# A hybrid streaming block on 8 cores: the head's activations scaled on VectorE, two more warm-ups, the last chunk's relu one piece later, and the last three weight pieces taken half by half

## The chip, the cores and the metric

The kernel runs on all 8 cores of one Trainium2 chip. Each core computes 128 of the 1024 rows and streams the whole set of weights through its own memory; the cores don't talk to each other. The metric is device time in microseconds of the slowest core. The engines are TensorE (PE, with PEld for its weight loads), VectorE (DVE), ScalarE (ACT), GpSimd (POOL) and SyncE (SP), which here only issues DMAs.

## The reference

One block of a residual stream x (1024 rows of 1024): a norm, a projection to four 512-wide parts (h, b, c, v), a gated short convolution over three rows and a causal pooling over 2, 4, 8 and 16 rows, an output projection, a second norm, a squared-ReLU MLP with 4096 hidden columns, and a last norm.

```
xn = rmsnorm(x, norm_mix_g)
proj = xn @ w_in                                  # h, b, c, v, each 512 wide
y = concat(b * conv3(c * h), pool(v) @ pool_w * pool_scale)
x = x + y @ w_out
hid = square(relu(rmsnorm(x, norm_mlp_g) @ w_ff1))    # 4096 wide
x = x + hid @ w_ff2
return rmsnorm(x, norm_final_g)
```

## The kernel before

Weights arrive in 51 pieces, each of one to four blocks of 128x512 float32 (1 MB for a piece of four blocks). SP loads them in order into the ring `raw` (32 blocks), as far ahead as the ring and twelve landing semaphores allow: from piece 12 on a load waits for `w_lo_ready`, VectorE's count of pieces that it has finished.

Float32 products are made of three products of a reduced float32. So each piece n is split: ScalarE copies it to `w_hi` (`split_hi`, L370), VectorE subtracts to get `w_lo` (`split_lo`, L488), and TensorE makes three passes over its blocks in `products` (L734): activations hi by weights hi, then hi by lo and lo by hi, in one or the other order. The last piece's `w_lo` is made by GpSimd (L353). Activations are split in the same way: `xt_hi` (ScalarE, L379) and `xt_lo` (VectorE, L499) are the eight 128x128 blocks of the transposed input; `hid_hi`, `hid_lo` those of the hidden activations (tile names left_hi, left_lo).

Every engine runs its own list in the order written, and semaphores join the lists. The order around a piece is set by small tables of lags: "after the split of piece FF1_END[c] + lag". The MLP goes in 8 chunks of 512 hidden columns. For a chunk c: two pieces of w_ff1 (the second is FF1_END[c]), a relu on ScalarE (L458), relu times the sum on VectorE (L618, `hid`), four transposes on TensorE (L770), hid_hi (L463) and hid_lo (L622), and two pieces of w_ff2, a chunk later.

The end of the stream, with L for FF1_END[7]: L+1 and L+2 are the w_ff2 pieces of chunk 6 (columns 0 to 511 and 512 to 1023), L+3 is that of chunk 7 for columns 0 to 511, and L+4, L+5, L+6 (two, one and one block) are those of chunk 7 for columns 512 to 1023. These last three are multiplied by `last_products` (L748) in 256-wide halves, which the code calls quarters, in banks 0 and 2. Behind them VectorE adds (L638), ScalarE and VectorE sum squares, a chain of one-column operations gives `final_rstd` (L642 to L662), VectorE scales the upper 512 columns (L665) and ScalarE the lower 512 (L477), and SP and ScalarE each issue one 256 KB store.

At the front, the first DMA (`head`) brings constants, blocks 0 and 1 of the transposed input and piece 0; a later one (`x_t_rest`) the other six blocks. TensorE multiplies `ones` in `warm_up` until the first piece is there. The first two pieces also need `halo_t`, made by GpSimd (L323) from a copy of ScalarE.

Of the kernel before, what the change touches and what calls it, by code (L numbers as in the profile page):

```python
# [22 lines left out]
KB = D // P  # L23
JB = WIDE // P
NH = D // WIDE
# [45 lines left out]
RELU_LAG = [2] + [3] * (CHUNKS - 3) + [2, 1]  # L71
SQUARE_LAG = [1] + [2] * (CHUNKS - 2) + [1]
TRANSPOSE_LAG = [1] + [2] * (CHUNKS - 2) + [1]
# [26 lines left out]
WARM_UPS = 10  # L100
# [26 lines left out]
def build(nc):  # L127
# [14 lines left out]
    with ExitStack() as ctx:  # L142
# [55 lines left out]
        xt_hi_ready, xt_ready = sem("xt_hi_ready"), sem("xt_ready")  # L198
# [83 lines left out]
        def _(sp):  # L282
# [20 lines left out]
            sp.wait_ge(scaled, 1)  # L303
            sp.dma_start(out[:, wide(1)], result[:, wide(1)]).then_inc(stored, 16)
            sp.wait_ge(stored, 16 * NH)
# [56 lines left out]
        def _(act):  # L362
# [9 lines left out]
            def activations_hi(norm, blocks):  # L372
                gain_at = (COL_GAIN_MIX, COL_GAIN_MLP)[norm]
                for k in blocks:
                    if norm == 0:
                        act.wait_ge(raw_landed[0] if k < PAIR else x_t_rest_landed, 16)
                    elif k % PAIR == 0:
                        act.wait_ge(x_transposed, k // PAIR + 1)
                    nc.scalar.activation(xt_hi[:, k, :], transposed_block(norm, k), ACT.Copy,  # L379
                                         scale=cols[:, gain_at + k:gain_at + k + 1]).then_inc(xt_hi_ready, 1)  # L380
# [4 lines left out]
            activations_hi(0, range(PAIR))  # L385
# [97 lines left out]
        def _(dve):  # L483
# [7 lines left out]
            def activations_lo(norm, blocks):  # L491
                gain_at = (COL_GAIN_MIX, COL_GAIN_MLP)[norm]
                for k in blocks:
                    if norm == 0:
                        dve.wait_ge(xt_hi_ready, k + 1)
                    elif k % PAIR == 0:

                        dve.wait_ge(xt_hi_ready, KB + k + PAIR)
# [32 lines left out]
            nc.vector.memset(ones[:, :], 1.0).then_inc(ones_ready, 1)  # L531
            activations_lo(0, range(PAIR))
            split_lo(0)
# [102 lines left out]
            for i, at in enumerate(QUARTERS):  # L636
# [28 lines left out]
            nc.vector.scalar_tensor_tensor(result[:, wide(1)], x[:, wide(1)], final_rstd[:, :], gain[:, wide(1)],  # L665
                                           ALU.mult, ALU.mult).then_inc(scaled, 1)

        @block.tensor
        def _(pe):
# [31 lines left out]
            def wait_activations(p, kk, lo):  # L701

                norm = {"v": 0, "ff1": 1}.get(p.kind)
                if norm is not None and p.c == 0:
                    pe.wait_ge(xt_ready if lo else xt_hi_ready, KB * norm + p.k0 + kk + 1)
# [9 lines left out]
            def products(n, middle=None, at=0):  # L715
# [4 lines left out]
                fresh = p.kind == "out" or p.kind == "ff1" and p.c == 0 or p.kind == "ff2" and p.n == 0  # L720
# [17 lines left out]
            def last_products(n):  # L738

                p = PIECES[n]  # L740
                pe.wait_ge(w_hi_ready, n + 1)
                for q in range(len(QUARTERS)):
                    for i in range(3 * p.nk):
                        kk, step = i % p.nk, i // p.nk
                        if step == 2 and kk == 0:
                            wait_lo(n)
                        at = split_block(n, kk, q * QUARTER, QUARTER)
                        done = nc.tensor.matmul(psum[BANK_LAST[q]][:, 0:QUARTER], block_of(p, kk)[step == 1],  # L748
                                                (w_lo if step == 2 else w_hi)[:, at], start=p.k0 == 0 and i == 0,
                                                stop=p.k0 + p.nk == JB and i == 3 * p.nk - 1)  # L750
                    if p.k0 + p.nk == JB:
                        done.then_inc(quarter_done, 1)
                    elif q == len(QUARTERS) - 1:
                        done.then_inc(piece_done, 1)
# [81 lines left out]
            for n in range(2, len(PIECES)):  # L836
# [19 lines left out]
                elif p.kind == "ff2" and p.c == CHUNKS - 1 and p.n == NH - 1:  # L856
                    last_products(n)
# [13 lines left out]
                for c in range(CHUNKS):  # L871
# [63 lines left out]
```

## Time and profile before

| what | value |
|---|---|
| median of 2 runs | 163.67 us (163.65 to 163.69) |
| profiled execution, device time | 163.82 us |
| its span on the slowest core (core 6) | 162.3 us |
| spans of the other cores | 160.0 to 161.6 us |
| mean granted TensorE clock of the cores | 0.986 to 0.996 |
| busy in the span, PE / DVE / ACT / POOL | 92% / 79% / 69% / 7% |
| moved by DMA | 47.92 MB, mean 295 GB/s |

The span runs from the first to the last instruction of a core; 1.5 us of the device time lie around it. All times below are of core 6 in the profiled execution. Busy time of TensorE is not its work at peak, since matmuls overlap and their ends are modelled; the distance between starts tells its pace.

### The profile page before, as it was taken

The page shows a single profiled execution, that of the slowest core. Times are in us where ns is not written, and L with a number is a line of the kernel's source. Part 1 is how long each engine was busy: PE and PEld are TensorE (multiplying, and loading weights), DVE is VectorE, ACT ScalarE, POOL GpSimd, SP SyncE. Part 2 cuts the span into 40 slices and gives each one's busy share as a digit, 9 for nine tenths or more (in the row PEclk, how much of TensorE's full clock was granted, in tenths as well). Part 3 has the DMA queues.
Part 4 walks back from the last instruction along what each step waited for, and adds up shares of the span by engine and source line. Part 5 has one row for each costly group of instructions (what it writes and reads, how often), then busy time and mean ns, then how long its engine had stood idle before and what let it go on. Part 6 is the DMA issues. An engine that isn't in the chain of part 4 may idle for free.

```text
span 162.3 us, 2361 instructions; the slowest of 8 cores (160.0 to 162.3 us)
## 1 busy us (share of the span) xinstructions
PE 150.1 (92%) x696; PEld 120.8 (74%) x696; DVE 128.9 (79%) x128; ACT 111.7 (69%) x119; POOL 12.1 (7%) x26
## 2 busy tenths in 40 slices
PE   6896999999999999999999999999999999989930
PEld 6664888788888887888888888878877868867820
DVE  0457753878988889999998876999897898798951
ACT  3558539599898758696865757797578577669031
POOL 4183005000000000000000000000000000000330
PEclk9999999999999999999999999999999999999997
DMA  3899999999999999999999999999999999971003
GB/s 105 244 290 337 316 305 369 347 311 337 335 366 317 335 349 353 321 335 341 321 335 325 353 327 327 364 329 333 341 335 333 335 343 353 304 263 45 0 0 129
DMA packets 8043, 47.92 MB, mean 295 GB/s; under 512 B 928, under 2 KB 928, under 8 KB 3040
## 3 DMA queue, kind: packets, MB, share of 16 engines
q1 hardware_dynamic: 7888, 47.52, 88.0%
q10 hardware_dynamic: 144, 0.26, 0.4%
q8 instruction: 6, 0.10, 0.3%
q14 instruction: 5, 0.04, 0.1%
HBM read 47.25 MB, written 0.52 MB: 294 GB/s over the span
## 4 chain that ended last, share of the span: by engine, by line
DMA 40%; PE 39%; DVE 8%; issue 6%; ACT 4%; SPq 1%; DVEq 0%; ACTq 0%
DMA raw<-weights 35%; PE bank L734 27%; DVE w_lo L488 6%; DMA raw<-x_t_rest 5%; PE bank L764 3%; PE bank L761 3%; ACT w_hi L370 2%; PE bank L748 2%; PE bank L770 1%; ACT xt_hi L379 1%; ACT mixer L458 1%; PE bank L798 1%; PE bank L806 1%; PE bank L795 1%; PE bank L826 1%
## 5 line engine op out<-in xcount | busy, mean ns | idle before, releaser
L488 DVE TENSOR_TENSOR w_lo<-raw,w_hi 128x2048 fp32r<-128x2048 f32 (+2 forms) x50 | 100.5, 2024 | 13.7 <-ACT w_hi L370 12.8
L370 ACT ACTIVATE w_hi<-raw 128x2048 fp32r<-128x2048 f32 (+2 forms) x51 | 85.3, 1680 | 25.8 <-DMA raw<-weights 24.8
L734 PE MATMUL bank<-w_hi,xt_hi 128*128 128x512 f32 x96 | 28.0, 404 | 1.9 <-ACT w_hi L370 1.9
L734 PE MATMUL bank<-w_lo,xt_hi 128*128 128x512 f32 x96 | 27.3, 396 | 0.2 <-DVE w_lo L488 0.2
L734 PE MATMUL bank<-w_hi,xt_lo 128*128 128x512 f32 x96 | 26.6, 391 | 0.0
L734 PE MATMUL bank<-w_lo,left_hi 128*128 128x512 f32 x76 | 21.0, 397 | 1.7 <-DVE w_lo L488 1.7
L734 PEld LDWEIGHTS bank<-w_lo,xt_hi 128*128 128x128 f32 x96 | 17.6, 188 | 5.9 <-issue 2.5
L734 PEld LDWEIGHTS bank<-w_hi,xt_hi 128*128 128x128 f32 x96 | 17.1, 188 | 6.0 <-issue 3.1
L734 PEld LDWEIGHTS bank<-w_hi,xt_lo 128*128 128x128 f32 x96 | 18.0, 188 | 3.9
L734 PE MATMUL bank<-w_hi,left_hi 128*128 128x512 f32 x76 | 20.5, 392 | 0.0
L734 PE MATMUL bank<-w_hi,left_lo 128*128 128x512 f32 x76 | 20.5, 391 | 0.0
L734 PEld LDWEIGHTS bank<-w_lo,left_hi 128*128 128x128 f32 x76 | 13.8, 188 | 6.1 <-issue 3.6
L734 PEld LDWEIGHTS bank<-w_hi,left_hi 128*128 128x128 f32 x76 | 14.1, 188 | 3.2 <-issue 0.3
L734 PEld LDWEIGHTS bank<-w_hi,left_lo 128*128 128x128 f32 x76 | 14.2, 188 | 3.0
L353 POOL TENSOR_TENSOR w_lo<-raw,w_hi 128x512 fp32r<-128x512 f32 x1 | 1.3, 1297 | 121.9 <-ACT w_hi L370 121.9
L618 DVE TENSOR_TENSOR hid<-bank,mixer 128x512 f32<-128x512 f32 x8 | 5.5, 687 | 3.2 <-ACT mixer L458 3.2
L761 PE MATMUL bank<-w_hi,halo_t 128*128 128x512 f32 x24 | 7.3, 394 | 0.0
L764 PE MATMUL bank<-w_lo,halo_t 128*128 128x512 f32 x24 | 7.3, 391 | 0.0
L499 DVE SCALAR_TENSOR_TENSOR xt_lo<-raw,xt_hi 128x128 fp32r<-128x128 f32 x8 | 2.5, 368 | 4.8 <-ACT xt_hi L379 4.8
L458 ACT ACTIVATE mixer<-bank 128x512 f32<-128x512 f32 x8 | 4.7, 586 | 2.4 <-PE bank L734 2.4
L776 PE MATMUL bank<-ones 128*128 128x128 f32 x20 | 4.6, 428 | 1.5 <-DVE ones L531 1.5
L622 DVE TENSOR_TENSOR left_lo<-bank,left_hi 128x512 fp32r<-128x512 f32 x8 | 5.5, 683 | 0.0
(100 smaller groups left out, 102.0 us busy)
## 6 DMA issues: line engine op xcount, KB each, us to landing
raw<-weights SPq DMA_DIRECT2D x39, 1024.0 KB, 19.5
raw<-weights SPq DMA_DIRECT2D x8, 512.0 KB, 12.1
raw<-weights SPq DMA_DIRECT2D x3, 256.0 KB, 18.9
raw<-head SPq DMA_DIRECT2D x1, 480.0 KB, 3.9
raw<-x_t_rest SPq DMA_DIRECT2D x1, 384.0 KB, 8.5
pool_map_head_sb<-pool_map_head SPq DMA_DIRECT2D x1, 288.0 KB, 17.3
out<-mixer ACTq DMA_DIRECT2D x1, 256.0 KB, 2.5
out<-mixer SPq DMA_DIRECT2D x1, 256.0 KB, 2.8
```

The source lines that it names most:

```text
L370: nc.scalar.activation(w_hi[:, in_split(n)], raw[:, in_raw(n)], ACT.Copy).then_inc(w_hi_ready, 1)
L379: nc.scalar.activation(xt_hi[:, k, :], transposed_block(norm, k), ACT.Copy, scale=cols[:, gain_at + k:gain_at + k + 1]).then_inc(xt_hi_rea ...
L458: nc.scalar.activation(relu[c % 2], psum[BANK_FF1[c % 2]][:, :], ACT.Relu).then_inc(relu_ready, 1)
L488: nc.vector.tensor_tensor(w_lo[:, in_split(n)], raw[:, in_raw(n)], w_hi[:, in_split(n)].bitcast(F32), ALU.subtract).then_inc(w_lo_ready, 1)
L499: nc.vector.scalar_tensor_tensor(xt_lo[:, k, :], transposed_block(norm, k), cols[:, gain_at + k:gain_at + k + 1], xt_hi[:, k, :].bitcast(F32),
L618: nc.vector.tensor_tensor(hid[:, c % 2, :], psum[BANK_FF1[c % 2]][:, :], relu[c % 2], ALU.mult).then_inc(hid_ready, 1)
L622: nc.vector.tensor_tensor(hid_lo[:, c % 2, :, :], by_block(psum[BANK_HID[c % 2]][:, :]), hid_hi[:, c % 2, :, :].bitcast(F32), ALU.subtract ...
L734: done = nc.tensor.matmul(target(p), stationary, moving, start=first and i == 0, stop=last and i == 3 * p.nk - 1)
L748: done = nc.tensor.matmul(psum[BANK_LAST[q]][:, 0:QUARTER], block_of(p, kk)[step == 1], (w_lo if step == 2 else w_hi)[:, at], start=p.k0 = ...
L761: nc.tensor.matmul(psum[BANK_HALO[p.kind]][:, :], halo_t[:, p.k0 + kk, :], w_hi[:, split_block(n, kk)], start=first and kk == 0, stop=False)
L764: done = nc.tensor.matmul(psum[BANK_HALO[p.kind]][:, :], halo_t[:, p.k0 + kk, :], w_lo[:, split_block(n, kk)], start=False, stop=last and ...
L776: nc.tensor.matmul(psum[BANK_WARM][:, 0:P], ones[:, :], ones[:, :], start=True, stop=True)
```

## The change

Four edits:

- Front: `xt_hi` of blocks 0 and 1 is made by VectorE (`tensor_scalar_mul`, two 128x128 operations) and no more by ScalarE, and is counted on a semaphore of its own. VectorE makes `w_lo` of piece 0 ahead of the two `xt_lo`, and TensorE takes the weights-lo pass of piece 0 before the activations-lo pass.
- Twelve warm-up matmuls in place of ten.
- Chunk 7: the relu on ScalarE comes behind the split of L+2, not of L+1; the product on VectorE behind the `w_lo` of L+2, not of L+1; and TensorE transposes inside piece L+2, ahead of its third pass, and not before that piece.
- End: `last_products` runs over all of L+4, L+5 and L+6 for the first 256 columns, and then for the other 256. VectorE's last scaling is two 256-wide operations, and SP stores each of them, 128 KB at a time. GpSimd makes `w_lo` of L+6 as before.

```diff
-RELU_LAG = [2] + [3] * (CHUNKS - 3) + [2, 1]
-SQUARE_LAG = [1] + [2] * (CHUNKS - 2) + [1]
-TRANSPOSE_LAG = [1] + [2] * (CHUNKS - 2) + [1]
+LAST_PIECES = range(FF2_END[CHUNKS - 1][0] + 1, len(PIECES))
+
+RELU_LAG = [2] + [3] * (CHUNKS - 3) + [2, 2]
+SQUARE_LAG = [1] + [2] * (CHUNKS - 1)
+TRANSPOSE_LAG = [1] + [2] * (CHUNKS - 2)
 HIDDEN_HI_LAG = [4] + [5] * (CHUNKS - 2) + [3]
...
-WARM_UPS = 10
+WARM_UPS = 12
...
                 load(n)
-            sp.wait_ge(scaled, 1)
-            sp.dma_start(out[:, wide(1)], result[:, wide(1)]).then_inc(stored, 16)
-            sp.wait_ge(stored, 16 * NH)
+            for i, at in enumerate(QUARTERS):
+                sp.wait_ge(scaled, i + 1)
+                sp.dma_start(out[:, at], result[:, at]).then_inc(stored, 16)
+            sp.wait_ge(stored, 16 * (1 + len(QUARTERS)))
...
                     if norm == 0:
-                        act.wait_ge(raw_landed[0] if k < PAIR else x_t_rest_landed, 16)
+                        act.wait_ge(x_t_rest_landed, 16)
                     elif k % PAIR == 0:
...
-            activations_hi(0, range(PAIR))
             split_hi(0)
...
                 for k in blocks:
-                    if norm == 0:
-                        dve.wait_ge(xt_hi_ready, k + 1)
+                    if norm == 0 and k < PAIR:
+                        dve.wait_ge(first_xt_hi_ready, k + 1)
+                    elif norm == 0:
+                        dve.wait_ge(xt_hi_ready, k + 1 - PAIR)
                     elif k % PAIR == 0:
-                        dve.wait_ge(xt_hi_ready, KB + k + PAIR)
+                        dve.wait_ge(xt_hi_ready, KB + k)
                     nc.vector.scalar_tensor_tensor(xt_lo[:, k, :], transposed_block(norm, k),
...
             nc.vector.memset(ones[:, :], 1.0).then_inc(ones_ready, 1)
+            dve.wait_ge(raw_landed[0], 16)
+            for k in range(PAIR):
+                nc.vector.tensor_scalar_mul(xt_hi[:, k, :], x_t(k),
+                                            cols[:, COL_GAIN_MIX + k:COL_GAIN_MIX + k + 1]).then_inc(first_xt_hi_ready, 1)
+            split_lo(0)
             activations_lo(0, range(PAIR))
-            split_lo(0)
             split_lo(1)
...
             dve.wait_ge(gain_ready, 1)
-            nc.vector.scalar_tensor_tensor(result[:, wide(1)], x[:, wide(1)], final_rstd[:, :], gain[:, wide(1)],
-                                           ALU.mult, ALU.mult).then_inc(scaled, 1)
+            for at in QUARTERS:
+                nc.vector.scalar_tensor_tensor(result[:, at], x[:, at], final_rstd[:, :], gain[:, at],
+                                               ALU.mult, ALU.mult).then_inc(scaled, 1)
...
                 if norm is not None and p.c == 0:
-                    pe.wait_ge(xt_ready if lo else xt_hi_ready, KB * norm + p.k0 + kk + 1)
+                    k = p.k0 + kk
+                    if lo:
+                        pe.wait_ge(xt_ready, KB * norm + k + 1)
+                    elif norm == 0 and k < PAIR:
+                        pe.wait_ge(first_xt_hi_ready, k + 1)
+                    else:
+                        pe.wait_ge(xt_hi_ready, KB * norm + k + 1 - PAIR)
                 if p.kind == "out" and p.n == 0:
...
-                fresh = p.kind == "out" or p.kind == "ff1" and p.c == 0 or p.kind == "ff2" and p.n == 0
+                fresh = n == 0 or p.kind == "out" or p.kind == "ff1" and p.c == 0 or p.kind == "ff2" and p.n == 0
                 passes = ["hi hi", "hi lo", "lo hi"] if fresh else ["hi hi", "lo hi", "hi lo"]
...
-            def last_products(n):
-
-                p = PIECES[n]
-                pe.wait_ge(w_hi_ready, n + 1)
+            def last_products():
+
                 for q in range(len(QUARTERS)):
-                    for i in range(3 * p.nk):
-                        kk, step = i % p.nk, i // p.nk
-                        if step == 2 and kk == 0:
-                            wait_lo(n)
-                        at = split_block(n, kk, q * QUARTER, QUARTER)
-                        done = nc.tensor.matmul(psum[BANK_LAST[q]][:, 0:QUARTER], block_of(p, kk)[step == 1],
-                                                (w_lo if step == 2 else w_hi)[:, at], start=p.k0 == 0 and i == 0,
-                                                stop=p.k0 + p.nk == JB and i == 3 * p.nk - 1)
-                    if p.k0 + p.nk == JB:
-                        done.then_inc(quarter_done, 1)
-                    elif q == len(QUARTERS) - 1:
-                        done.then_inc(piece_done, 1)
+                    for n in LAST_PIECES:
+                        p = PIECES[n]
+                        pe.wait_ge(w_hi_ready, n + 1)
+                        for i in range(3 * p.nk):
+                            kk, step = i % p.nk, i // p.nk
+                            if step == 2 and kk == 0:
+                                wait_lo(n)
+                            at = split_block(n, kk, q * QUARTER, QUARTER)
+                            done = nc.tensor.matmul(psum[BANK_LAST[q]][:, 0:QUARTER], block_of(p, kk)[step == 1],
+                                                    (w_lo if step == 2 else w_hi)[:, at], start=p.k0 == 0 and i == 0,
+                                                    stop=p.k0 + p.nk == JB and i == 3 * p.nk - 1)
+                    done.then_inc(quarter_done, 1)
...
                     products(n, lambda: transpose_stream(1), 6).then_inc(piece_done, 1)
-                elif p.kind == "ff2" and p.c == CHUNKS - 1 and p.n == NH - 1:
-                    last_products(n)
+                elif n == FF1_END[CHUNKS - 1] + 2:
+                    products(n, lambda: transpose_hidden(CHUNKS - 1), 8).then_inc(piece_done, 1)
+                elif n >= LAST_PIECES.start:
+                    if n == LAST_PIECES.start:
+                        last_products()
                 elif p.kind in BANK_HALO:
...
                     transpose_blocks(BANK_Z, z_sb, z_transposed)
-                for c in range(CHUNKS):
+                for c in range(CHUNKS - 1):
                     if n == FF1_END[c] + TRANSPOSE_LAG[c]:
                         transpose_hidden(c)
```

Three places where engines wait show what moves. On VectorE at the front, before (raw is a landed piece, xt_hi and xt_lo the split input):

```order
L531 MEMSET ones 128x128
L499 SCALAR_TENSOR_TENSOR xt_lo<-raw,xt_hi 128x128 [waits xt_hi_ready] x2
L488 TENSOR_TENSOR w_lo<-raw,w_hi 128x512 [waits w_hi_ready] x2
L488 TENSOR_TENSOR w_lo<-raw,w_hi 128x1024 [waits w_hi_ready]
L499 SCALAR_TENSOR_TENSOR xt_lo<-raw,xt_hi 128x128 [waits xt_hi_ready] x6
```

and now:

```order
L535 MEMSET ones 128x128
L538 TENSOR_SCALAR xt_hi<-raw 128x128 [waits raw_landed0]
L538 TENSOR_SCALAR xt_hi<-raw 128x128
L490 TENSOR_TENSOR w_lo<-raw,w_hi 128x512 [waits w_hi_ready]
L503 SCALAR_TENSOR_TENSOR xt_lo<-raw,xt_hi 128x128 [waits first_xt_hi_ready] x2
L490 TENSOR_TENSOR w_lo<-raw,w_hi 128x512 [waits w_hi_ready]
L490 TENSOR_TENSOR w_lo<-raw,w_hi 128x1024 [waits w_hi_ready]
```

Two operations are new on VectorE, and the `w_lo` of piece 0 stands ahead of the two `xt_lo`.

On VectorE at the end of the stream, before, from the `w_lo` of L+1 on (the first row holds those of L-1, L and L+1; left_lo is hid_lo):

```order
L488 TENSOR_TENSOR w_lo<-raw,w_hi 128x2048 [waits w_hi_ready,piece_done] x3
L622 TENSOR_TENSOR left_lo<-bank,left_hi 128x512 [waits hid_hi_ready]
L618 TENSOR_TENSOR hid<-bank,mixer 128x512 [waits relu_ready]
L488 TENSOR_TENSOR w_lo<-raw,w_hi 128x2048 [waits w_hi_ready,piece_done] x2
L622 TENSOR_TENSOR left_lo<-bank,left_hi 128x512 [waits hid_hi_ready]
```

and now:

```order
L490 TENSOR_TENSOR w_lo<-raw,w_hi 128x2048 [waits w_hi_ready,piece_done] x3
L630 TENSOR_TENSOR left_lo<-bank,left_hi 128x512 [waits hid_hi_ready]
L490 TENSOR_TENSOR w_lo<-raw,w_hi 128x2048 [waits w_hi_ready,piece_done]
L626 TENSOR_TENSOR hid<-bank,mixer 128x512 [waits relu_ready]
L490 TENSOR_TENSOR w_lo<-raw,w_hi 128x2048 [waits w_hi_ready,piece_done]
L630 TENSOR_TENSOR left_lo<-bank,left_hi 128x512 [waits hid_hi_ready]
```

The product of chunk 7 has moved from ahead of the `w_lo` of L+2 to between those of L+2 and L+3.

On TensorE before, L+5 and the first half of L+6 (bank0 takes the first 256 columns, bank2 the others):

```order
L748 MATMUL bank0<-w_hi,left_hi 128x256 [waits w_hi_ready]
L748 MATMUL bank0<-w_hi,left_lo 128x256
L748 MATMUL bank0<-w_lo,left_hi 128x256 [waits w_lo_ready]
L748 MATMUL bank2<-w_hi,left_hi 128x256
L748 MATMUL bank2<-w_hi,left_lo 128x256
L748 MATMUL bank2<-w_lo,left_hi 128x256 [waits w_lo_ready]
L748 MATMUL bank0<-w_hi,left_hi 128x256 [waits w_hi_ready]
L748 MATMUL bank0<-w_hi,left_lo 128x256
L748 MATMUL bank0<-w_lo,left_hi 128x256 [waits last_w_lo_ready]
```

and now, the end of the first half, from L+5 on, and the start of the second with L+4:

```order
L764 MATMUL bank0<-w_hi,left_hi 128x256 [waits w_hi_ready]
L764 MATMUL bank0<-w_hi,left_lo 128x256
L764 MATMUL bank0<-w_lo,left_hi 128x256 [waits w_lo_ready]
L764 MATMUL bank0<-w_hi,left_hi 128x256 [waits w_hi_ready]
L764 MATMUL bank0<-w_hi,left_lo 128x256
L764 MATMUL bank0<-w_lo,left_hi 128x256 [waits last_w_lo_ready]
L764 MATMUL bank2<-w_hi,left_hi 128x256 [waits w_hi_ready]
L764 MATMUL bank2<-w_hi,left_hi 128x256
L764 MATMUL bank2<-w_hi,left_lo 128x256 x2
```

All of bank0 now comes ahead of all of bank2, and the `w_lo` of L+5 and L+6 are asked for earlier.

## Rows read from the trace of the kernel before

**Rows 1.** The page, part 4: the chain that ended last, by engine

```profile
DMA 40%; PE 39%; DVE 8%; issue 6%; ACT 4%; SPq 1%; DVEq 0%; ACTq 0%
```

**Rows 2.** Stretches: busy us (instructions) by engine, granted PE clock, DMA share, GB/s

```profile
120.00:140.00 20.00, 19.49 (x90) 15.56 (x89) 17.20 (x10) 13.73 (x10) 0.00 (x0) 1.00 1.01 341
```

**Rows 3.** Timeline, front: start us, us, instruction, [idle before <-releaser]

```profile
1.47 4.61 PE L776 MATMUL bank<-ones 128*128 128x128 f32 x20 [1.47 <-DVE ones L531]
...
5.10 0.69 ACT L379 ACTIVATE xt_hi<-raw 128x128 fp32r<-128x128 f32 x2 [2.19 <-DMA raw<-head]
...
5.61 0.64 DVE L499 SCALAR_TENSOR_TENSOR xt_lo<-raw,xt_hi 128x128 fp32r<-128x128 f32 x2 [4.28 <-ACT xt_hi L379]
5.70 0.61 ACT L370 ACTIVATE w_hi<-raw 128x512 fp32r<-128x512 f32 x1
6.41 0.69 DVE L488 TENSOR_TENSOR w_lo<-raw,w_hi 128x512 fp32r<-128x512 f32 x1 [0.17 <-ACT w_hi L370]
...
6.57 0.47 PE L734 MATMUL bank<-w_hi,xt_hi 128*128 128x512 f32 x1 [0.49 <-ACT w_hi L370]
...
6.91 0.63 ACT L370 ACTIVATE w_hi<-raw 128x512 fp32r<-128x512 f32 x1 [0.60 <-DMA raw<-weights]
...
7.88 0.77 POOL L323 TENSOR_TENSOR halo_t<-halo_scaled_t,halo_t 128x128 fp32r<-128x128 f32 x1 [2.32 <-ACT halo_t L390]
...
11.03 1.86 ACT L379 ACTIVATE xt_hi<-raw 128x128 fp32r<-128x128 f32 x6 [1.39 <-DMA raw<-x_t_rest]
...
14.12 0.71 PE L734 MATMUL bank<-w_hi,xt_hi 128*128 128x512 f32 x2 [1.38 <-ACT w_hi L370]
```

**Rows 4.** The chain that ended last: start us, us, what

```profile
33.88 0.89 PE bank L795 x8
```

**Rows 5.** Timeline, ACT, DVE and PE around pieces L+1 to L+3

```profile
142.29 0.60 ACT L458 ACTIVATE mixer<-bank 128x512 f32<-128x512 f32 x1 [0.66 <-PE bank L734]
142.78 1.91 ACT L370 ACTIVATE w_hi<-raw 128x2048 fp32r<-128x2048 f32 x1
...
143.76 1.15 PE L734 MATMUL bank<-w_lo,left_hi 128*128 128x512 f32 x4 [0.71 <-DVE w_lo L488]
144.13 0.68 DVE L618 TENSOR_TENSOR hid<-bank,mixer 128x512 f32<-128x512 f32 x1
...
145.79 1.92 ACT L370 ACTIVATE w_hi<-raw 128x2048 fp32r<-128x2048 f32 x1 [1.10 <-DMA raw<-weights]
...
147.61 0.58 ACT L463 ACTIVATE left_hi<-bank 128x512 fp32r<-128x512 f32 x1
...
147.88 2.29 DVE L488 TENSOR_TENSOR w_lo<-raw,w_hi 128x2048 fp32r<-128x2048 f32 x1 [0.73 <-ACT w_hi L370]
...
150.32 1.17 PE L734 MATMUL bank<-w_lo,left_hi 128*128 128x512 f32 x4 [0.41 <-DVE w_lo L488]
```

**Rows 6.** Timeline, from the last splits to the last instruction

```profile
150.38 1.30 POOL L353 TENSOR_TENSOR w_lo<-raw,w_hi 128x512 fp32r<-128x512 f32 x1 [121.88 <-ACT w_hi L370]
...
151.35 2.01 DVE L488 TENSOR_TENSOR w_lo<-raw,w_hi 128x1024 fp32r<-128x1024 f32 x2
...
152.90 0.47 PE L748 MATMUL bank<-w_lo,left_hi 128*128 128x256 f32 x2
...
155.24 0.28 PE L748 MATMUL bank<-w_lo,left_hi 128*128 128x256 f32 x1
155.27 0.88 DVE L638 SCALAR_TENSOR_TENSOR x_rows<-bank,inv_mean,x_rows 128x256 f32<-128x256 f32 x2 [1.25 <-PE bank L748]
...
158.32 0.75 DVE L665 SCALAR_TENSOR_TENSOR mixer<-x_rows,final_rstd,mixer 128x512 f32<-128x512 f32 x1 [0.18 <-DVE final_rstd L662]
...
159.15 0.34 SPq L304 DMA_DIRECT2D out<-mixer  x1
```

**Rows 7.** The page, part 6: DMA issues, count, KB each, us to landing

```profile
out<-mixer SPq DMA_DIRECT2D x1, 256.0 KB, 2.8
```

**Rows 8.** Stretches, columns as in rows 2, while both stores move their data

```profile
160.50:161.00 0.50, 0.00 (x0) 0.00 (x0) 0.00 (x0) 0.00 (x0) 0.00 (x0) 0.50 1.09 422
```

More of the change, by code:

```diff
@@ L197, in build @@
         x_transposed = sem("x_transposed")
-        xt_hi_ready, xt_ready = sem("xt_hi_ready"), sem("xt_ready")
+        first_xt_hi_ready, xt_hi_ready, xt_ready = sem("first_xt_hi_ready"), sem("xt_hi_ready"), sem("xt_ready")
         halo_scaled, halo_hi_ready, halo_ready = sem("halo_scaled"), sem("halo_hi_ready"), sem("halo_ready")
```

## The prediction

> **What bounds the kernel now.** I read the chain that ended last first: by engine it is 40% DMA and 39% TensorE [rows 1], so two things bound together. The stretches say how. From 120 to 140 us TensorE is busy 19.49 of 20 us at a granted clock of 1.00 (the upper level, 2.4 GHz), while the DMA share is 1.01 at 341 GB/s [rows 2]; its 90 matmuls in that time give a pace of 0.22 us for one, 0.23 for the 512-wide ones. The middle of the kernel has no idle time that this change could take. All four edits lie in the first 15 us and the last 20 us, so those were read instruction by instruction: what each engine waits for just before it starts, and what the next engine waits for after that.
>
> At the front the waits that end last are landings. Piece 1's split starts at 6.91 us when its DMA lands, and ScalarE's six other `xt_hi` start at 11.03 us when `x_t_rest` lands; they take 1.86 us, and piece 3, with which TensorE goes on, starts at 14.12 us after 1.38 us idle [rows 3]. Everything TensorE does before 14.12 has a wait behind it.
>
> At the end the landing of L+3 releases ScalarE at 145.79 us (1.10 us idle). From it a straight line runs: split 1.92 us, `w_lo` 147.88 to 150.17, TensorE's second pass of L+3 at 150.32 after 0.41 us idle [rows 5]. Then come the last splits, 24 short matmuls, the add, the norm, the scaling and the store [rows 6]. A change has to touch that line, or what follows it, to count.
>
> **Front.** Removed from ScalarE: two `xt_hi` scalings, 0.69 us from 5.10, so the split of piece 0 starts at about 5.10 and not 5.70, and ends at 5.71. Added to VectorE: two `tensor_scalar` on 128x128, which no row shows; the nearest are its two `xt_lo` of the same shape, 0.64 us together [rows 3]. They read one tensor and not two, so between 0.3 and 0.64; I take 0.5, with both ends harmless. VectorE then has `xt_hi` from 5.1 to 5.6, `w_lo` of piece 0 (0.69 us) to 6.45, two `xt_lo` to 7.1, and is free before piece 1's `w_hi`, which ends at 6.91 + 0.63 = 7.54. So TensorE could begin piece 0 at about 5.97 and not 6.57. That is 0.6 us which nothing behind it can use: piece 1 waits for its landing, the halo products for GpSimd's tile at 7.88 + 0.77 = 8.65, the pieces behind for 14.12. Gain at the end 0. If the landing of `x_t_rest` were not there, all 0.6 would count; that is the bound.
>
> **Warm-ups.** 20 records (two for each matmul) span 4.61 us [rows 3], 0.23 us each. Eight records of the same width later take 0.89 us, 0.11 each [rows 4]. So the warm-ups ran at half the later pace, that of the lower of the two levels (1.2 GHz). Two more matmuls are 4 records, 0.92 us at that pace or 0.44 at the other: they end between 6.5 and 7.0 us and push piece 0 behind the 5.97 of above. From 7.0 its three products (0.23 us each) end at 7.7, beside piece 1, which is not split before 7.54 and not multiplied before about 7.8. Cost 0, hidden under piece 1's landing and then under the 8.65; with those gone it would be 0.4 to 1.0.
>
> **Relu, product and transposes of chunk 7.** ScalarE: the relu waited 0.66 us for TensorE's piece L at 142.29, and the split of L+2 began only behind it, at 142.78, with no wait for a landing [rows 5]. Now that split comes first. ScalarE is free at 141.6 (142.29 less the 0.66 idle), so it starts between 141.6 and 142.8 and ends between 143.5 and 144.7; the relu, 0.6 us, ends by 144.1 to 145.3, ahead of the landing at 145.79. VectorE: `hid` used to run at 144.13 for 0.68 us with the `w_lo` of L+2 behind. Now `w_lo` (2.29 us) runs from 144.2 at best or 144.8 at worst to 146.5 or 147.1, `hid` to 147.2 or 147.8, and both ends lie before 147.88, where the `w_lo` of L+3 starts anyway after 0.73 us idle. What is queued behind the moved wait is that `w_lo`, and it isn't touched. TensorE: L+1 ends at 143.76 + 8 x 0.23 = 145.6 as before; two passes of L+2 bring it to 147.5, where it now asks for `hid`, and waits 0 to 0.4 us. Transposes and third pass end at 148.9 to 149.3, the first pass of L+3 at 149.8 to 150.2, still before 150.32. `hid_hi`, at 147.61 before, comes at 148.2 to 148.6 instead; behind it on ScalarE stand the splits of L+4 to L+6, 2.1 us, so those end by 151.3 at the latest. VectorE wants L+4's at 151.35, GpSimd L+6's. Everything slips into the 0.41 us that TensorE waits for the `w_lo` of L+3. Gain 0, loss 0; the cover is 0.1 us thin in the worse case.
>
> **The last three pieces.** The first of the two adds started at 155.27 on the end of bank 0 (0.11 us behind it) and took 0.44, so the second was queued until 155.71, although bank 2 was done at 155.24 + 0.28 = 155.52 [rows 6]. With the halves split, bank 0 is done over a microsecond earlier and the second add starts 0.11 behind the last matmul: 0.08 us won. Against it, TensorE now asks for L+5's `w_lo` earlier. VectorE's two splits run from 151.35 to 153.36; TensorE is at L+4's third pass at 152.90 and, four matmuls of 0.12 us on (19 steps from 152.90 to 155.24), wants L+5's at 153.39, which it gets at 153.51 (the 0.15 us from 150.17 to 150.32 of rows 5). Cost 0.12. L+6's, by GpSimd from 150.38 to 151.68, or up to 1 us later now, is wanted at 153.9: hidden, by at least 1 us. Sum: +0.04. ScalarE's square of the first half also comes earlier, but VectorE's own square of the second half starts behind the second add as before and the norm needs both, so I count nothing for it.
>
> **The store.** One 512-wide scaling is 0.75 us, two 256-wide ones at 0.44 (the rate of the two adds) 0.88, overlapping a little: the second ends 0.09 later [rows 6]. By the row, the 256 KB store took 2.8 us from issue to landing [rows 7] while ScalarE's ran beside it. SP now issues the first 128 KB at about 158.9 and the second at 159.28. No row shows a 128 KB store: the upper bound is 2.8 us again; the two stores together moved 422 GB/s [rows 8], at which 128 KB are 0.31 us, so 2.5 if its own data are half, and 2.2 if ScalarE's are out of its way too. I take 2.5, which is nearest the row. Net +0.09 - 0.3 = -0.2, between +0.1 and -0.5.
>
> Two rules of the Trainium skill speak to this. Its page "DMA: Bandwidth & Descriptors", section on the anatomy of one DMA, gives every DMA a fixed cost of some 2.0 us and adds only bytes at 436 GB/s; by that 128 KB would land in 2.3 us (an estimate from the page) and the sum would be -0.4 and not -0.2. Its page "VectorE: DVE Perf Modes", section on the TRN2 errata, asks for tiles of 512 elements and more, since each instruction pays a fixed time; this speaks against halving the scaling, and the trace agrees with 0.88 beside 0.75 us.
>
> **The sum.** Front 0, warm-ups 0, chunk 7 0, last pieces +0.04, store -0.2: -0.17 us. The profiled execution took 163.82 us, 0.15 above the median of 163.67. Against the profile 163.65; against the median **163.5 us**.
>
> **Rivals.** First, the cover of chunk 7 fails (slower). Place: TensorE, in the middle of L+2, waiting for `hid`. If the split of L+2 starts later than 142.8 us, relu, `w_lo`, `hid` and transposes all shift with it; the point at which it costs is 0.1 us beyond that, for L+3's `w_lo` then starts after 147.88. At 0.5 us late the end moves by 0.4 and the result is about 164.0. For it: L+2's landing is not visible and L+3's is 145.79. Against: ScalarE found L+2 landed at 142.78.
>
> Second, the front counts (faster). If TensorE's early start moved something that the landings don't hold, up to 0.6 us would come on top: 162.9. Against it stands the wait on `x_t_rest`. Third, the store gains nothing, because the split halves queue as one: 163.8. Fourth, the change doesn't do what it says: the two halves of the last pieces stay tied by L+5's `w_lo`, more than 0.12 us; that is inside the third's size.
>
> **Chances and range.** Forecast (163.3 to 163.7) 0.55; third and fourth, 163.7 to 163.9, 0.2; cover fails, around 164.0, 0.12; front counts, around 162.9, 0.1; anything else 0.03. The slowest core also differs by landings from one execution to the next, which widens both ends a little. The range 162.9 to 164.2 leaves out less than 2 in 10. A change of over 2%, about what a measurement of this kernel can tell from none, would be 3.3 us; no case reaches it: faster 0.01, within 2% 0.98, slower 0.01.
>
> **What would show it.** Right: piece 3 still starts near 14.1 us after a wait for `w_hi`; ScalarE still waits for L+3's landing; the `w_lo` of L+3 starts right behind its `w_hi`; TensorE waits before L+3's second pass, and a little before L+5's third; the second add follows the last matmul by 0.11 us; the last 128 KB land in about 2.5 us. Wrong: TensorE starts the second pass of L+3 on `hid_hi` or the transposes, or piece 3 starts before 13.5 us.

## The result

| | before | after |
|---|---|---|
| median | 163.62 us (163.21 to 176.28, 13 runs) | 164.58 us (163.72 to 176.24, 14 runs) |
| ratio | | 1.0059, interval 1.0039 to 1.0079 |
| profiled execution | 163.82 us | 164.67 us |
| its slowest core | | core 2, span 163.1 us |

In some executions, whatever the kernel, the cores of one die ran at a lower granted clock and the time came out 11 us and more longer (the 176 us in the table); the ratios and differences leave these executions out, and the mean spans of the experiments leave such cores out.

The changed kernel is slower by 0.96 us (0.64 to 1.29). A second measurement on another chip gave 164.53 beside 163.68 us, ratio 1.0046 (1.0014 to 1.0078). The forecast was 163.5 and its range ended at 164.2. The prediction is wrong: the loss is small, 0.6%, but it is there, and the change was expected to do nothing or gain a little.

Views of the changed kernel, in the order of the rows before. First the chain that ended last, by engine:

```profile
DMA 41%; PE 34%; DVE 11%; ACT 6%; issue 4%; SPq 1%; DVEq 1%; ACTq 0%
```

VectorE's share has grown from 8% to 11% and TensorE's has fallen from 39% to 34% against [rows 1]. The stretches of core 2 (columns as in rows 2), middle and stores:

```profile
120.00:140.00 20.00, 19.33 (x89) 15.54 (x88) 16.98 (x10) 13.35 (x10) 0.00 (x0) 1.00 1.00 343
...
161.00:161.50 0.50, 0.00 (x0) 0.00 (x0) 0.00 (x0) 0.00 (x0) 0.00 (x0) 0.50 1.09 404
```

The middle is the same as [rows 2]: granted clock 1.00 (2.4 GHz), 343 GB/s beside 341. The stores move 404 GB/s beside the 422 of [rows 8]. Part 6 of the page, DMA issues, KB each, us to landing:

```profile
out<-mixer SPq DMA_DIRECT2D x2, 128.0 KB, 2.0
out<-mixer ACTq DMA_DIRECT2D x1, 256.0 KB, 2.2
```

The 2.0 us stand for two stores and are their middle. One by one (core 2):

```profile
L307 SPq DMA_DIRECT2D out<-mixer x2: 344/365/386, 160.0 to 160.4; - x2
...
DMA to landing us min/median/max: 1.7/2.0/2.4
```

The first landed after 1.7 us and the second, issued at 160.4 and the last thing that the core waits for, after 2.4: only with 2.4 does the span end 0.3 us behind the landing, as it did before. So against the 2.8 us of [rows 7] the last store is 0.4 us shorter, and it is issued 0.97 us after the scaling began instead of 0.83. On the eight cores the second store took 2.2 to 2.4 us; the one store before took 2.6 to 2.9.

The front of core 2, answering to [rows 3]:

```profile
1.48 5.46 PE L789 MATMUL bank<-ones 128*128 128x128 f32 x24 [1.48 <-DVE ones L535]
...
5.23 0.63 ACT L373 ACTIVATE w_hi<-raw 128x512 fp32r<-128x512 f32 x1 [2.32 <-DMA raw<-head]
5.25 0.72 DVE L538 TENSOR_SCALAR xt_hi<-raw 128x128 fp32r<-128x128 f32 x2 [3.92 <-DMA raw<-head]
...
6.59 0.77 PE L749 MATMUL bank<-w_hi,xt_hi 128*128 128x512 f32 x1
...
13.66 0.70 PE L749 MATMUL bank<-w_hi,xt_hi 128*128 128x512 f32 x2 [0.46 <-ACT w_hi L373]
```

The two `tensor_scalar` took 0.72 us. They end at 5.97, yet TensorE begins piece 0 at 6.59, 0.02 later than before, without a wait behind the warm-ups. Piece 3 waits for its `w_hi` as before.

From the landing of L+3 on, core 2, answering to [rows 5]:

```profile
144.20 0.58 ACT L460 ACTIVATE mixer<-bank 128x512 f32<-128x512 f32 x1
144.51 2.28 DVE L490 TENSOR_TENSOR w_lo<-raw,w_hi 128x2048 fp32r<-128x2048 f32 x1
...
146.08 1.92 ACT L373 ACTIVATE w_hi<-raw 128x2048 fp32r<-128x2048 f32 x1 [1.29 <-DMA raw<-weights]
146.71 0.68 DVE L626 TENSOR_TENSOR hid<-bank,mixer 128x512 f32<-128x512 f32 x1
...
147.87 0.60 PE L783 MATMUL bank<-ident,hid 128*128 128x128 f32 x4
148.16 2.29 DVE L490 TENSOR_TENSOR w_lo<-raw,w_hi 128x2048 fp32r<-128x2048 f32 x1 [0.78 <-ACT w_hi L373]
...
148.62 0.60 ACT L465 ACTIVATE left_hi<-bank 128x512 fp32r<-128x512 f32 x1 [0.62 <-PE bank L783]
149.11 2.09 ACT L373 ACTIVATE w_hi<-raw 128x1024 fp32r<-128x1024 f32 x3
...
150.60 1.16 PE L749 MATMUL bank<-w_lo,left_hi 128*128 128x512 f32 x4
...
151.40 1.29 POOL L356 TENSOR_TENSOR w_lo<-raw,w_hi 128x512 fp32r<-128x512 f32 x1 [123.31 <-ACT w_hi L373]
...
151.63 2.74 DVE L490 TENSOR_TENSOR w_lo<-raw,w_hi 128x1024 fp32r<-128x1024 f32 x2
...
153.92 0.47 PE L764 MATMUL bank<-w_lo,left_hi 128*128 128x256 f32 x2 [0.77 <-DVE w_lo L490]
...
156.39 0.28 PE L764 MATMUL bank<-w_lo,left_hi 128*128 128x256 f32 x1
156.77 0.48 DVE L646 SCALAR_TENSOR_TENSOR x_rows<-bank,inv_mean,x_rows 128x256 f32<-128x256 f32 x1 [0.95 <-PE bank L764]
...
159.43 0.88 DVE L674 SCALAR_TENSOR_TENSOR mixer<-x_rows,final_rstd,mixer 128x256 f32<-128x256 f32 x2 [0.18 <-DVE final_rstd L670]
```

Down to the second pass of L+3 nothing is lost on this core: it starts 4.52 us after the split that L+3's landing releases (146.08 to 150.60), and 4.53 us before (145.79 to 150.32). On the other cores it is 4.53 to 4.63, and 4.94 on core 6. The loss stands in the next rows. GpSimd's one `w_lo` ran from 150.38 before, 4.59 us after that split, and now runs 5.32 after it; in the old order VectorE joined it 0.33 us before it was done, in the new order it overlaps for 1.06 us. VectorE's last two `w_lo` take 2.74 us where they took 2.01 [rows 6], and TensorE waits 0.77 us for L+4's, where its row had no wait.

On core 3 the order is the other one:

```profile
150.04 2.90 DVE L490 TENSOR_TENSOR w_lo<-raw,w_hi 128x1024 fp32r<-128x1024 f32 x2
150.16 2.23 POOL L356 TENSOR_TENSOR w_lo<-raw,w_hi 128x512 fp32r<-128x512 f32 x1 [122.71 <-ACT w_hi L373]
...
153.09 0.36 PE L764 MATMUL bank<-w_lo,left_hi 128*128 128x256 f32 x1 [0.98 <-DVE w_lo L490]
```

VectorE was first, GpSimd's took 2.23 us instead of 1.29, and then VectorE's second one stood behind GpSimd's: 2.90 us for the two. L+4's `w_lo` was in time and L+5's was not, 0.98 us late.

So two engines that subtract beside each other exclude one another. The eight cores fit exclusion and not a shared pace. Where GpSimd was first (cores 1, 2, 4 and 7), its operation took its usual 1.29 to 1.30 us, and TensorE started L+4's third pass 1.22 or 1.23 us after its end, whether the two overlapped by 0.78 us or by 1.08. Where VectorE was first (cores 0, 3, 5 and 6; on core 5 the two starts are 0.02 us apart), GpSimd's ended 2.35 to 2.37 us after VectorE's start, although it began up to 0.42 us later, and TensorE started L+5's third pass 0.69 or 0.70 us after that end. With a shared pace the first one would be slowed too, and these distances would change with the overlap. On all eight cores of the kernel before the distance from GpSimd's end to L+4's third pass is the same 1.22 or 1.23 us, with 0.33 us of overlap: it already paid a little. The Trainium skill has this as a rule, on its page "SBUF — State Buffer", section "Who interferes with whom": a VectorE operation with both inputs in SBUF and a GpSimd operation that reads SBUF take turns at a shared pair of ports, whole instructions at a time, and the later of the two is blocked. Here `raw` and `w_hi` both lie in SBUF on both engines, and both orders of it are in the rows above.

**The measure used from here on** is the time from the start of L+3's split to the start of the last scaling ("the tail"), since landings shift everything ahead of it from core to core. Before: 145.79 to 158.32, 12.53 us, and 12.52 to 12.55 on all eight cores. Changed: 146.08 to 159.43, 13.35 us on core 2, 13.10 to 13.55 on the eight, mean 13.40: +0.86. From the start of the last scaling to the end of the span it was 3.86 us on average and is 3.60: −0.26, the store. Sum +0.60. In the second measurement the tail's mean was 13.32 and the last stretch 3.70, +0.78 and −0.16 against the same trace of before: +0.62, beside a mean core span that moved by +0.72 ± 0.11. The two stretches account for that within its error. The 0.96 us of the first measurement is the slowest core's, and what it has beyond the +0.60 wasn't separated.

### The profile page after: what moved, and what is told of

Read it like the earlier page. It is cut to its first block, busy times and chain, and to the rows that moved or that the text cites. A ratio compares the mean times of both kernels' runs of the same rounds, so it can differ in the third digit from the quotient of the medians.

```text
span 163.1 us, 2374 instructions; the slowest of 8 cores (160.3 to 163.1 us)
## 1 busy us (share of the span) xinstructions
PE 151.4 (93%) x700; PEld 121.8 (75%) x700; DVE 129.9 (80%) x131; ACT 111.4 (68%) x117; POOL 12.9 (8%) x26
## 4 chain that ended last, share of the span: by engine, by line
DMA 41%; PE 34%; DVE 11%; ACT 6%; issue 4%; SPq 1%; DVEq 1%; ACTq 0%
DMA raw<-weights 41%; PE bank L749 22%; DVE w_lo L490 9%; ACT w_hi L373 5%; PE bank L777 3%; PE bank L774 3%; PE bank L764 2%; PE bank L783 1%; DVE xt_lo L503 1%; PE bank L811 1%; PE bank L808 1%; PE bank L819 1%; PE bank L855 1%; SPq L288 1%; ACT xt_hi L382 1%
## 5 line engine op out<-in xcount | busy, mean ns | idle before, releaser
L789 PE MATMUL bank<-ones 128*128 128x128 f32 x24 | 5.5, 426 | 1.5 <-DVE ones L535 1.5
L789 PEld LDWEIGHTS bank<-ones 128*128 128x128 f32 x24 | 5.2, 332 | 1.4 <-issue 1.4
```

Of the source, the lines that this page charges most:

```text
L789: nc.tensor.matmul(psum[BANK_WARM][:, 0:P], ones[:, :], ones[:, :], start=True, stop=True)
```

## The experiments

For every experiment the mean span of the cores is compared, with its standard error where it matters, beside the kernel before on the same chip; experiments 9 to 12 also compare device times. All kernels compute the whole reference.

**1. The chunk-7 edit alone, on the kernel before.**

```diff
-RELU_LAG = [2] + [3] * (CHUNKS - 3) + [2, 1]
+RELU_LAG = [2] + [3] * (CHUNKS - 3) + [2, 2]
 (SQUARE_LAG and TRANSPOSE_LAG as in the change)
+                elif n == FF1_END[CHUNKS - 1] + 2:
+                    products(n, lambda: transpose_hidden(CHUNKS - 1), 8).then_inc(piece_done, 1)
-                for c in range(CHUNKS):
+                for c in range(CHUNKS - 1):
```

> The kernel before with one edit alone: chunk 7's relu, product and transposes one piece later. Theory (collision): the later transposes hold hid_hi back, ScalarE's splits of L+4 to L+6 come about 1 us later, GpSimd's w_lo of L+6 then runs beside VectorE's w_lo of L+4 and both touch the same memory, so VectorE's two last w_lo take 2.7 to 2.9 us together and not 2.0, and TensorE waits some 0.7 us before L+4's third pass (0.2 before). Time 0.6 to 0.8 us above the kernel before. Rival (thin cover): TensorE is late itself, its second pass of L+3 starts behind hid_hi and not behind w_lo, the two last w_lo stay at 2.0 us; same time lost elsewhere. Rival (other edits): no more than 0.2 us.

Measured: mean span +0.41 ± 0.13 us; tail 12.84 to 13.41, that is +0.3 to +0.9 (mean +0.6). VectorE's two `w_lo` took 2.31 to 2.91 us. Less than expected on the span, but the edit alone brings the collision. The ratio of device times, 1.0019 (0.9973 to 1.0066), can't tell it from none. Core 4:

```profile
152.21 1.29 POOL L353 TENSOR_TENSOR w_lo<-raw,w_hi 128x512 fp32r<-128x512 f32 x1 [124.52 <-ACT w_hi L370]
...
152.30 2.88 DVE L488 TENSOR_TENSOR w_lo<-raw,w_hi 128x1024 fp32r<-128x1024 f32 x2
...
154.72 0.47 PE L748 MATMUL bank<-w_lo,left_hi 128*128 128x256 f32 x2 [0.91 <-DVE w_lo L488]
```

Where VectorE comes first (core 2, GpSimd's at 2.19 us, tail 12.84) the price is only 0.3, with TensorE late at L+5 and not at L+4: in the old order TensorE has the six matmuls of L+4's second half to do before it wants L+5's `w_lo`, in the half-by-half order it hasn't. Six matmuls of 0.12 us are 0.7 us, and the changed kernel loses about 1.0 in the same pattern (tails 13.52 to 13.55).

**2. The front and the warm-ups alone.** Before, with `WARM_UPS = 12`, the first two `xt_hi` on VectorE and the fresh bank of piece 0.

> The kernel before with the front edits alone: xt_hi of blocks 0 and 1 on VectorE, pass order of piece 0, twelve warm-ups. Theory (collision): no part of the loss is here, within 0.15 us of the kernel before, piece 3 still starts on its landing near 14 us. Rival (front counts): the 0.4 us of the measured loss that the traces don't explain is made here, so 0.3 to 0.5 us slower.

Measured: mean span +0.01 us, tail 12.53 to 12.56. Nothing on the cores, as predicted. Its device time against the kernel before came out at a ratio of 1.0049 (1.0006 to 1.0092) all the same; see the last section.

**3. The end alone.** Before, with the last three pieces half by half and the last scaling and store in two:

```diff
-                    for i in range(3 * p.nk):
+                    for n in LAST_PIECES:
+                        for i in range(3 * p.nk):
...
-            sp.wait_ge(scaled, 1)
-            sp.dma_start(out[:, wide(1)], result[:, wide(1)]).then_inc(stored, 16)
+            for i, at in enumerate(QUARTERS):
+                sp.wait_ge(scaled, i + 1)
+                sp.dma_start(out[:, at], result[:, at]).then_inc(stored, 16)
```

> The kernel before with the end edits alone: last three pieces half by half, last scaling and SP's store in two. Theory (collision): w_lo of L+4 and L+5 stay at 2.0 us; the second add gains 0.1 us, L+5's earlier wait costs 0.1, the store lands in 2.0 us and not 2.8 but is issued later, net 0.3 us faster. Rival (end costs): the earlier waits for w_lo cost more than the store gives, 0 to 0.3 us slower.

Measured: mean span −0.10 ± 0.13 us; tail 12.62 to 12.64, +0.09 to +0.11, with the two `w_lo` at 2.01 us. With no more collision than in the kernel before, the half-by-half order costs the small wait for L+5's `w_lo` and little else (TensorE's time from L+4's third pass to its end went from 2.62 to 2.75 us), and the span fits with the store giving it back, though its error doesn't show it. The 2.0 us of the expectation is the middle of the two stores again; the last one took 2.2 to 2.5.

**4. The collision alone.** The kernel before, with GpSimd's last `w_lo` held back and nothing else:

```diff
+            pool.wait_ge(all_but_last_added, 1)
             pool.wait_ge(w_hi_ready, last + 1)
```

> The kernel before with one wait more: GpSimd starts its w_lo of L+6 only when VectorE has done its add of the last-but-one sum (L628), that is, at about 151.5 us and beside VectorE's w_lo of L+4. Nothing else is moved, and TensorE wants that w_lo only at about 155.0. Theory (collision): the two last w_lo of VectorE take 2.7 to 2.9 us and not 2.0, TensorE waits 0.7 us more before L+4's third pass, 0.6 to 0.8 us slower. Rival (no shared resource): w_lo stays at 2.0 us and the time is that of the kernel before.

Measured: mean span +0.26 ± 0.10, tail 12.84 to 12.85; the ratio of device times is 1.0019 (0.9973 to 1.0064), which can't tell it from none. Core 3:

```profile
152.02 2.91 DVE L489 TENSOR_TENSOR w_lo<-raw,w_hi 128x1024 fp32r<-128x1024 f32 x2
152.37 2.01 POOL L354 TENSOR_TENSOR w_lo<-raw,w_hi 128x512 fp32r<-128x512 f32 x1 [124.32 <-DVE x_rows L629]
...
153.38 0.47 PE L749 MATMUL bank<-w_lo,left_hi 128*128 128x256 f32 x2
...
155.08 0.35 PE L749 MATMUL bank<-w_lo,left_hi 128*128 128x256 f32 x1 [0.27 <-DVE w_lo L489]
```

Both durations are here with chunk 7 untouched: 2.91 for the two on VectorE, 2.01 on GpSimd. The place of the wait was expected wrongly. VectorE came first, so L+4's third pass ran without one, even 0.19 us sooner after L+3's split than before (6.92 instead of 7.11): in the kernel before GpSimd's operation still touches the start of L+4's `w_lo`. The loss came later, at L+5, and was 0.3 and not 0.6 to 0.8.

**5. The changed kernel with the chunk-7 edit undone.**

> The changed kernel with chunk 7's relu, product and transposes put back where they were; front and end edits stay. Theory (collision): from the start of L+3's split to the last scaling 12.63 us on every core (12.54 before, 13.1 to 13.6 changed), VectorE's last two w_lo 2.01 us; with the store's 0.3 us the time is 0.1 to 0.3 us below the kernel before. Rival (the front costs too): this stretch is as said, but L+3's landing comes later and the time is 0.3 us or more above the kernel before.

Measured: mean span 160.52 beside 160.49 us (± 0.12 each), tail 12.64 to 12.65, the two `w_lo` 2.01 or 2.02. The loss is gone with this one edit.

**6. The changed kernel with GpSimd's share given back to VectorE** (GpSimd's own subtraction is taken out):

```diff
-                if n < len(PIECES) - 1:
-                    split_lo(n)
+                split_lo(n)
...
-                if n == len(PIECES) - 1:
-                    pe.wait_ge(last_w_lo_ready, 1)
-                else:
-                    pe.wait_ge(w_lo_ready, n + 1)
+                pe.wait_ge(w_lo_ready, n + 1)
```

> The changed kernel, all of it, but with w_lo of L+6 made by VectorE behind that of L+5, and no more by GpSimd. Theory (collision): the three last w_lo take 0.56 us each block at most, 2.6 us in all, TensorE's third pass of L+4 starts 6.9 us after L+3's split (7.6 to 7.9 changed), the stretch to the last scaling is 12.6 to 12.7 us, and the time 0.1 to 0.3 us below the kernel before, 0.8 below the changed one. Rival (thin cover, late transposes): without GpSimd TensorE is as late as in the changed kernel, the stretch stays above 13.1.

Measured: mean span 160.50 beside 160.49 us, tail 12.67 to 12.70. Chunk 7 is late here too, and it costs nothing once only one engine subtracts. This is the run that tells the collision from "the later `hid_hi` delays the end by itself". TensorE starts L+4's third pass 6.92 us after L+3's split on three of the four cores (7.08 on the other), as in experiment 12, where chunk 7 is not late.

**7. The front again**, on another chip.

> The front edits alone once more, on another chip. Collision: time within 0.15 us of the kernel before, as its last stretch is unchanged (12.54). Rival (front counts): 0.3 us or more slower, and L+3's split starts later on all cores.

Measured: mean span 160.48 beside 160.49 us. No effect on the cores again.

**8. The kernel before, with the last scaling and store in two and L+6's `w_lo` on VectorE**, the parts that seemed to pay:

> The kernel before with two edits: last scaling and SP's store in two, and w_lo of L+6 on VectorE and not on GpSimd. Collision theory: even in the kernel before, GpSimd's w_lo touches the start of L+4's w_lo (7.11 us from L+3's split to L+4's third pass, 6.92 where GpSimd came later); so 6.92 here, the stretch 12.35, the store 0.3 faster: 0.4 to 0.5 us below the kernel before. Rival (only the store counts): 0.3 below, with the stretch at 12.54.

Measured: mean span −0.23 ± 0.16. The tail was 12.35 us on three cores, 0.18 shorter than before, and 12.73 on core 2, where ScalarE splits L+3 right behind L+2 without a wait and TensorE is later against that split.

**9. The changed kernel again**, with 10 to 12 on a third chip:

> The changed kernel itself once more, beside the kernel before on one chip, so that the spans of all cores of many executions stand side by side. Collision theory: stretch from L+3's split to the last scaling 13.1 to 13.6 us, store 0.3 faster, so mean core span 0.5 to 0.7 us above that of the kernel before. Rival (something more is lost elsewhere): 0.9 us or more.

Measured: 164.53 beside 163.68 us, ratio 1.0046 (1.0014 to 1.0078), mean span +0.72 ± 0.11, tail 12.88 to 13.58.

**10. The edit undone (as 5).**

> The changed kernel without the chunk 7 edit, again, on another chip. Collision theory: mean core span 0.1 to 0.3 us below the kernel before, 0.7 to 0.9 below the changed one. Rival (front or end cost the rest): above the kernel before.

Measured: 163.65 us, ratio 1.0002 (0.9979 to 1.0025), mean span −0.06, tail 12.62 to 12.64 on seven cores and 12.82 on core 6. Core 0:

```profile
149.53 1.30 POOL L356 TENSOR_TENSOR w_lo<-raw,w_hi 128x512 fp32r<-128x512 f32 x1 [122.43 <-ACT w_hi L373]
...
150.50 2.02 DVE L490 TENSOR_TENSOR w_lo<-raw,w_hi 128x1024 fp32r<-128x1024 f32 x2
...
152.06 0.47 PE L764 MATMUL bank<-w_lo,left_hi 128*128 128x256 f32 x2
```

On core 6 ScalarE split L+3 right behind L+2, without a wait, and GpSimd was done 0.03 us before VectorE began:

```profile
147.71 1.34 POOL L356 TENSOR_TENSOR w_lo<-raw,w_hi 128x512 fp32r<-128x512 f32 x1 [120.92 <-ACT w_hi L373]
...
149.08 1.82 DVE L490 TENSOR_TENSOR w_lo<-raw,w_hi 128x1024 fp32r<-128x1024 f32 x2
```

So 1.82 us is what VectorE's two take alone, and the 2.01 of the kernel before [rows 6] holds 0.19 us of waiting for GpSimd.

**11. GpSimd's share on VectorE (as 6).**

> The changed kernel with w_lo of L+6 on VectorE, again, on another chip. Collision theory: stretch 12.67, mean core span 0.1 to 0.2 us below the kernel before. Rival: as slow as the changed kernel.

Measured: ratio 0.9998 (0.9971 to 1.0025), mean span −0.02, tail 12.68 to 12.69. Core 1:

```profile
150.81 2.42 DVE L484 TENSOR_TENSOR w_lo<-raw,w_hi 128x1024 fp32r<-128x1024 f32 x3
...
152.17 0.47 PE L754 MATMUL bank<-w_lo,left_hi 128*128 128x256 f32 x2
```

All three last `w_lo` take 2.42 us on VectorE alone, less than the two took beside GpSimd (2.47 to 2.91 in the changed kernel's first trace). In 10 and 11 the whole loss goes, each by its own edit. Both were expected 0.1 to 0.3 us under the kernel before, and are level with it.

**12. As 8.**

> The kernel before with the last scaling and store in two and w_lo of L+6 on VectorE, again, on another chip. Collision theory: stretch 12.35, mean core span 0.4 to 0.5 us below the kernel before, the fastest of all. Rival: only the store counts, 0.3 below.

Measured: mean span −0.35 ± 0.09 us, tail 12.34 to 12.38, but device time 163.85 beside 163.68, ratio 1.0013 (0.9991 to 1.0036). The cores end sooner and the time doesn't show it. No version tried beats the kernel before.

## Why the prediction was wrong

**The step that failed** is in the part on the last three pieces: "L+6's, by GpSimd from 150.38 to 151.68, or up to 1 us later now, is wanted at 153.9: hidden, by at least 1 us." Its times were right, GpSimd's moved by 0.73 us on core 2 and its result was in time. But it only asks when the result is wanted. It doesn't ask what the operation runs beside. The 0.73 us took GpSimd's operation from just ahead of VectorE's last two to the midst of them, and the runs show what that costs: 0.86 us of tail with the collision, 0.08 to 0.11 without it (5, 10; 0.28 on one core of 10), and 0.13 to 0.16 with chunk 7 as late as in the change but no `w_lo` on GpSimd (6, 11). The same slip is in "Gain 0, loss 0" of the chunk-7 part, which counted the later splits only against the moment at which VectorE and GpSimd want them.

**The sum's terms.** Last pieces: predicted +0.04, measured +0.09 to +0.11 with the collision away (3) and +0.86 with it. The 0.86 isn't an error of the two small terms: the second add did follow the last matmul closely (156.39 + 0.28 to 156.77, 0.10 us), and in 3 TensorE came to L+5's `w_lo` 0.60 us after L+4's, 0.12 more than four matmuls, as summed. Store: predicted −0.2, measured −0.26 over the stretch from the scaling to the end, and −0.16 in the second measurement. The last 128 KB landed in 2.4 us, where 2.5 was taken. By the Trainium skill's "DMA: Bandwidth & Descriptors", section on the anatomy of one DMA, the estimate was 2.3 us. That section describes DMAs that GpSimd issues, and these are issued by SyncE; the last store agrees with it within 0.1 us, while the first, at 1.7 us, took less than the section's fixed part of 2.0 alone.

**What held.** The front and the warm-ups gave 0 in the spans of the cores (2, 7), under the landings that were named; the device time of 2 alone did rise, outside the spans (last section). The 24 records took 5.46 us, to 6.94, inside the bounds of 6.5 to 7.0. On chunk 7, the split of L+2 now goes first, the relu ends before L+3's landing, `hid` ends at 147.39, ahead of L+3's `w_lo`, and `hid_hi` starts 1.0 us later by the clock, 0.72 after taking out the landing (146.08 instead of 145.79). On core 2 TensorE still enters L+3's second pass on `w_lo` and not on the transposes.

**The rivals.** "The cover of chunk 7 fails" named the right edit and a loss, but the wrong place and mechanism: most cores lose nothing up to L+3's second pass. It did happen on one core of run 9: core 4 waited 0.40 us for `hid` and reached that pass 0.36 us late (4.88 us after the split), but little of it reached the end, with a tail of 13.58 beside 13.52 on the other cores where VectorE came first. The third and fourth, near 163.8, and the faster one are out. The case that came, a later operation meeting another engine's, was none of the rivals.

**It could have been read.** [Rows 6] hold the meeting itself: GpSimd's operation ends at 150.38 + 1.30 = 151.68, 0.33 us after VectorE's has started at 151.35, so the 2.01 us that the prediction took for VectorE's two was not their pace alone. The trace of before holds another meeting, at the front, where it costs nothing (core 6):

```profile
9.37 0.29 POOL L333 TENSOR_SCALAR_AFFINE_SELECT bands_sb<-bands_sb 128x128 f32<-128x128 f32 x1
...
9.74 1.23 DVE L488 TENSOR_TENSOR w_lo<-raw,w_hi 128x1024 fp32r<-128x1024 f32 x1 [1.41 <-ACT w_hi L370]
9.79 1.33 POOL L337 TENSOR_SCALAR_AFFINE_SELECT bands_sb<-bands_sb 128x128 f32<-128x128 f32 x1
```

One `affine_select` takes 0.29 us and the next, of the same size, 1.33, because it starts 0.05 us after a `w_lo` of VectorE and has to outlast it: 9.74 + 1.23 = 10.97, and it ends at 11.12, 0.15 later. Two more on core 2 of the changed kernel, which started 0.30 and 0.32 us after such a `w_lo`, took 1.10 us each and also ended 0.15 us after it. A short GpSimd operation with two durations is the sign to look for.

## What to carry to other kernels

When an edit moves an operation of GpSimd in time, check not only who waits for its result but which operations of VectorE it now stands beside: if VectorE's has two inputs in SBUF and GpSimd's reads SBUF, as the subtractions here, they run one after the other, and the one with the tight deadline may be the one that waits. An order of work that asks for a result with no slack (here half by half) multiplies such a delay: with VectorE first, the same collision cost 0.3 us in the old order and about 1.0 in the new. And a helper engine that saves little is a risk: three subtractions on VectorE alone took 2.42 us, two beside the helper up to 2.91.

## What the hardware showed that was not expected

The gap between the device time and the span of the slowest core depends on the program. It is 1.50 to 1.60 us for the kernel before (35 runs), on average 1.54 for the changed one, 1.54 for 10, 1.66 for 4, 1.78 for 3 and 1.82 for 11, but 2.2 for the front alone (2) and 2.15 for 12. In the last two it also spreads most, from 1.75 to 2.35 us, where each of the others stays within 0.13. The same edits on another chip gave nearly the same gaps: 1.54 for 5, 1.86 for 6, 2.23 for 7 and 2.16 for 8. The gap takes back the 0.35 us that 12 gained in the spans, and accounts for most of the 1.0049 of 2, whose spans are those of before. It doesn't explain the loss of the changed kernel, whose gap is that of before. What sets it was not found and stays open: the trace shows nothing outside the span, and the size of the edit doesn't order it, since 2 alone has 2.2 and the changed kernel, which contains 2's edits, has 1.54.
